# A gated linear recurrence layer: value projection 512 columns wide in two phases instead of 256 wide in four

### Which function is being tuned?

```python
def hgrn2_mixer(h, w_in, lb, gnorm_g, w_out):
    proj = h @ w_in
    q, fz, i, g = split(proj)                    # 1024 columns each
    q = silu(q)
    f = lb + (1 - lb) * sigmoid(fz)
    k, logf, v = 1 - f, log(f), i
    # per head, with bcum the running sum of logf:
    #   scores[t, s] = sum_d q[t, d] * exp(bcum[t, d] - bcum[s, d]) * k[s, d]    (s <= t)
    #   o[t] = scores[t] @ v + (q[t] * exp(bcum[t])) @ S
    #   S    = decayed S + (k * decay).T @ v
    o = rmsnorm(o, gnorm_g) * silu(g)
    return o @ w_out

x = x + g1 * rmsnorm(hgrn2_mixer(rmsnorm(x) * (1 + sc1) + sh1, ...), post_mix_g)
x = x + g2 * rmsnorm(conv_ffn(rmsnorm(x) * (1 + sc2) + sh2, ...), post_ffn_g)
```

### Which lines change?

The values are projected four heads at a time (`HALF` = 4), in two phases of eight token tiles, each matmul 512 columns wide. A slab of value weights now holds two of the eight input tiles for four heads, and it is waited for when its first tile is used. The new TensorE order is `f` 0 to 3, values 0, `f` 4 to 7, `q`, values 1, `g`. Keys of heads 0 to 3 are turned between half token tiles of the first phase, those of 4 to 7 between halves of the forget projections and between `q` tiles. The levels stand between half token tiles of the second phase. The product of the first row with the state waits until the state is copied out and then uses its place in the bank; `outputs(2)` and `outputs(3)` move into the gate tiles. To make room, `scores` lies in the space of `k_all` and is zeroed later, the level masks are made in the space of `s_full` after the hidden states are split, and the sums of the modulation (`some_ada`) are placed elsewhere between VectorE's steps.

```diff
+    HALF = H // 2
+    PHASES = H // HALF
...
-        v_ring = sb("v_ring", [P, 4, 2 * P], F32, recur)
+        v_ring = sb("v_ring", [P, 4, HALF * P], F32, recur)
...
-        G_ORDER = [6, 7, 0, 1, 2, 3, 4, 5]
...
+        G_ORDER = list(range(H))
+        stream = []
+        for p in range(PHASES):
+            some = range(HALF * p, HALF * (p + 1))
+            stream += [("f", h) for h in some] + [("v", n) for n in some]
+        stream += [("q", h) for h in range(H)] + [("g", h) for h in G_ORDER]
...
+            value_phase(0, {0: [keys(1, 0), keys(1, 1), lambda: sigmoid_f(3)], 1: [keys(2, 0), keys(2, 1)],
+                            2: [keys(3, 0), keys(3, 1)],
+                            6: [lambda: split_hi(("f", 4)), lambda: split_hi(("f", 5)), lambda: split_hi(("f", 6))]})
...
             split_lo(("v", 0))
             split_lo(("v", 1))
+            split_lo(("v", 2))
             forget(1)
+            split_lo(("v", 3))
+            forget(2)
+            forget(3)
+            some_ada(12)
             split_lo(("f", 4))
...
             for n in range(1, LEVELS + 1):
                 take_level(n)
-                some_ada(1)
-                if n == 5:
-                    make_state(2)
+                if n >= MASKED:
+                    some_ada(1)
...
                 for k in range(KD):
-                    s = split_at["v", 2 * p + k // (KD // 2)] % SPLIT
-                    at_k = k % (KD // 2) * 2 * P
+                    slab = HALF * p + k // 2
+                    s = split_at["v", slab] % SPLIT
+                    at_k = k % 2 * HALF * P
+                    if i == 0 and k % 2 == 0:
+                        pe.wait_ge(w_lo, split_at["v", slab] + 1)
                     for m, (a, b) in enumerate(PARTS):
-                        last = pe.matmul(ps[:, bank, 0:2 * P], hT[:, a, k, tile * P:(tile + 1) * P],
-                                         w_split[:, s, b, at_k:at_k + 2 * P],
-                                         start=(k == 0 and m == 0), stop=(k == KD - 1 and m == 2))
+                        last = pe.matmul(ps[:, bank, :], hT[:, a, k, tile * P:(tile + 1) * P],
+                                         w_split[:, s, b, at_k:at_k + HALF * P],
+                                         start=(k == 0 and m == 0), stop=(k == KD - 1 and m == 2), skip_group_check=True)
+                    if p == 0 and i == NT - 1 and k % 2 == 1 and k < KD - 1:
+                        last.then_inc(v_w_used, 1)
+                    if k == KD // 2 - 1:
+                        for step in between.get(2 * i, ()):
+                            step()
...
+            def state_rows(p):
+
+                pe.wait_ge(s_copied, p + 1)
+                for u in range(HALF):
+                    last = pe.matmul(ps[:, S_BANK, u * P:(u + 1) * P], kdT[0:1, u, 0, :],
+                                     v_row[:, u * P:(u + 1) * P], start=(u == 0), stop=True, skip_group_check=True)
+                last.then_inc(row_made, 1)
...
+            values(0, {0: [keys(0, 0)], 1: [keys(0, 1)], 2: [keys(1, 0)], 3: [keys(1, 1)], 4: [keys(2, 0)], 5: [keys(2, 1)],
+                       6: [keys(3, 0)], 7: [keys(3, 1)]},
+                   {3: [0], 4: [1], 5: [2, 3], 6: [4, 5], 7: [6]})
+            forget_half(4, 0, 2)
+            state_rows(0)
+            forget_half(4, 1)
+            forget_half(5, 0, 3)
+            forget_half(5, 1)
+            turn_keys(4, 0)
+            forget_half(6, 0, 4)
+            turn_keys(4, 1)
+            forget_half(6, 1)
+            turn_keys(5, 0)
+            forget_half(7, 0, 5)
+            turn_keys(5, 1)
+            forget_half(7, 1)
...
                 own_tile("q", h, Q_PLACE[h], h_own)
+                if h in (0, 1):
+                    turn_keys(6, h)
+                if h in (4, 6):
+                    turn_keys(7, h // 2 - 2)
             pe.wait_ge(q_made, 2)
...
+            steps = {n + 1: [lambda n=n: level(n)] for n in range(1, LEVELS + 1)}
+            steps |= {10: [lambda: outputs(0)], 11: [lambda: mean_o(0), lambda: outputs(1)], 13: [lambda: mean_o(1)]}
+            values(1, steps, {i: [i - 1] for i in range(1, NT)})
+
+            pe.wait_ge(v_copied, NT * PHASES)
             for i, h in enumerate(G_ORDER):
...
+                if i == 1:
+                    state_rows(1)
+                if i in (3, 4):
+                    outputs(i - 1)
+                if i in (4, 6):
+                    mean_o(i // 2)
                 own_tile("g", h, G_PLACE[h], h_own)
...
-    w_i = w_in[:, 2 * D:3 * D].reshape(2, D_TILES // 2, P, D_TILES // 2, 2 * P)
+    w_i = w_in[:, 2 * D:3 * D].reshape(D_TILES // 2, 2, P, 2, D // 2)
```

More of the change, by code:

```diff
@@ L165, in hybrid_layer @@
         sig_small = decay
-        o_sq = k_all[:, 0, 0:2 * OWN]
-        o_root = k_all[:, 1, 0:2 * OWN]
-        o_inv = k_all[:, 1, 2 * OWN:4 * OWN]
+        k_flat = k_all[:, :, :].rearrange("p a t -> p (a t)")
+        scores = k_flat[:, 0:H * P].rearrange("p (h t) -> p h t", t=P)
+        o_sq = k_flat[:, H * P:H * P + 2 * OWN]
+        o_root = k_flat[:, H * P + 2 * OWN:H * P + 4 * OWN]
+        level_mask = s_full[:, 0:3, :].rearrange("p h t -> p (h t)")[:, 0:MASKED * P // 2].rearrange("p (n t) -> p n t", t=P // 2)
         ffn = ExitStack()
@@ L227, in hybrid_layer @@
         own_copied = sem("own_copied")
+        rest_made = sem("rest_made")
         masks_made = sem("masks_made")
@@ L245, in hybrid_layer @@
         v_copied = sem("v_copied")
+        v_w_used = sem("v_w_used")
         v_used = sem("v_used")
+        row_made = sem("row_made")
         s_copied = sem("s_copied")
@@ L317, in hybrid_layer @@
         LAG = 4
+        SUMS_BEFORE = 23
         WARM, BETWEEN, BEHIND = 10, 5, 8
@@ L497, in _ @@
                 copy_own(u)
-            pool.memset(not_first[:, :], 1.0)
-            link(pool.memset(level_mask[:, :, :], 1.0))
+            link(pool.memset(not_first[:, :], 1.0))
             link(pool.affine_select(out=not_first[:, :], in_=not_first[:, :], compare_op=ALU.not_equal, fill=0.0, base=0,
                                     pattern=[[0, 1]], channel_multiplier=1))
+            pool.wait_ge(vec_in, 16)
+            pool.tensor_tensor(rest[:, :], not_first[:, :], valid_sb[:, 1:2], ALU.mult).then_inc(rest_made, 1)
+            pool.wait_ge(h_split, len(UNITS))
+            pool.memset(cell_scores[:, :, :], 0.0)
+            link(pool.memset(level_mask, 1.0))
             for j in range(MASKED):
@@ L515, in _ @@
                 rows = slice(c * CELL, (c + 1) * CELL)
[L516 to L524, removed]
+                pool.tensor_copy(own_ident[rows, :], ident[rows, rows])
+                last = pool.tensor_copy(own_mask[rows, :, :], level_mask[rows, :, c * CELL // 2:(c + 1) * CELL // 2])
+            last.then_inc(masks_made, 1)
             for m in range(STARTS, len(ada_items)):
+                if m == STARTS + SUMS_BEFORE + ADA:
+                    pool.wait_ge(keys_turned, 2 * H)
+                    pool.memset(scores, 0.0).then_inc(scores_zero, 1)
                 if m >= STARTS + ADA:
@@ L641, in copy_values @@
                 if n == 0:
-                    sa.wait_ge(masks_made, 1)
+                    sa.wait_ge(rest_made, 1)
                 if tile == 1:
-                    sa.activation(v_row[:, :], ps[0:1, V_BANK[n % 2], 0:2 * P], ACT.Copy, scale=valid_sb[0:1, 1:2])
-                sa.activation(dst, ps[:, V_BANK[n % 2], 0:2 * P], ACT.Copy,
+                    if p > 0:
+                        sa.wait_ge(row_made, p)
+                    sa.activation(v_row[:, :], ps[0:1, V_BANK[n % 2], :], ACT.Copy, scale=valid_sb[0:1, 1:2])
+                sa.activation(dst, ps[:, V_BANK[n % 2], :], ACT.Copy,
                               scale=rest[:, :] if tile == 1 else valid_sb[:, tile:tile + 1]).then_inc(v_copied, 1)
@@ L679, in value_phase @@
                         step()
-                copy_state(p)
             def keys(h, part):
                 return lambda: copy_keys(h, part)
[L685 to L689, removed]
+            split_hi(("f", 3))
+            sigmoid_f(0)
+            split_hi(("v", 0))
+            split_hi(("v", 1))
             split_hi(("v", 2))
+            sigmoid_f(1)
+            split_hi(("v", 3))
+            copy_keys(0, 0)
+            sigmoid_f(2)
+            copy_keys(0, 1)
+            value_phase(0, {0: [keys(1, 0), keys(1, 1), lambda: sigmoid_f(3)], 1: [keys(2, 0), keys(2, 1)],
+                            2: [keys(3, 0), keys(3, 1)],
+                            6: [lambda: split_hi(("f", 4)), lambda: split_hi(("f", 5)), lambda: split_hi(("f", 6))]})
+            split_hi(("f", 7))
+            copy_state(0)
             sigmoid_f(4)
-            split_hi(("v", 3))
-            split_hi(("f", 6))
+            split_hi(("v", 4))
+            copy_keys(4, 0)
             sigmoid_f(5)
-            split_hi(("f", 7))
-            value_phase(1, {1: [keys(4, 0)], 2: [keys(4, 1)], 4: [keys(5, 0)], 5: [keys(5, 1)]})
```

(100 more changed lines are left out.)

63 lines of the change are left out of this document (11 added, 52 removed).

### What did one profiled run look like?

The page is one execution under the profiler, slowest core; times in us unless marked ns, Lnnn a source line. Parts: engine busy times, 40 slices in busy tenths (PEclk is TensorE's granted clock), DMA queues, the critical chain, the costliest instruction groups (busy, mean ns, idle before and its releaser), DMA issues.

```text
span 446.1 us, 7781 instructions; the slowest of 8 cores (440.7 to 446.1 us)
## 1 busy us (share of the span) xinstructions
PE 423.2 (95%) x3158; PEld 389.8 (87%) x3158; DVE 281.2 (63%) x543; ACT 156.5 (35%) x265; POOL 65.3 (15%) x111
## 2 busy tenths in 40 slices
PE   5879689999999999999999999999899999999994
PEld 2857568899989998899999999999699999999993
DVE  1988996897239524664475533253578776777675
ACT  5664863243222222013211113120365344444443
POOL 2603888401001100000000000000000000000000
PEclk9988899999999999998888888888888899999998
DMA  7996851455706745279242110799954999999601
GB/s 204 321 335 216 271 177 47 134 188 164 211 12 186 222 159 163 74 221 313 90 136 97 47 48 1 225 308 338 340 206 152 289 334 330 316 309 327 209 1 48
DMA packets 23942, 86.65 MB, mean 194 GB/s; under 512 B 2657, under 2 KB 2785, under 8 KB 23906
## 3 DMA queue, kind: packets, MB, share of 16 engines
q1 hardware_dynamic: 19298, 69.37, 48.2%
q0 software_dynamic: 4608, 16.78, 11.9%
HBM read 85.62 MB, written 0.52 MB: 193 GB/s over the span
## 4 chain that ended last, share of the span: by engine, by line
PE 43%; issue 42%; DVE 7%; ACT 1%; DVEq 0%; POOLq 0%; POOL 0%; ACTq 0%
PE ps L1323 18%; PE ps L1287 15%; PE ps L1364 3%; DVE hT L887 3%; PE ps L1339 2%; DVE ada_first L845 2%; PE ps L1264 1%; ACT h_f L569 1%; PE ps L1393 1%; ACT hT L573 1%; DVE hT L886 0%; PE ps L1344 0%; PE ps L1381 0%; DVE ada_raw L845 0%; DVE w_split L868 0%
## 5 line engine op out<-in xcount | busy, mean ns | idle before, releaser
L1323 PE MATMUL ps<-w_split,hT 128*128 128x256 f32 x768 | 104.9, 297 | 0.0
L1287 PE MATMUL ps<-hT,w_split 128*128 128x512 f32 x384 | 93.3, 402 | 9.1 <-DVE hT L887 8.2
L1323 PEld LDWEIGHTS ps<-w_split,hT 128*128 128x128 f32 x768 | 99.5, 206 | 0.6
L1287 PEld LDWEIGHTS ps<-hT,w_split 128*128 128x128 f32 x384 | 73.5, 194 | 26.8 <-DVE hT L887 10.1
L1552 PEld LDWEIGHTS ps<-h,ffn_w 128*128 128x128 f32 x672 | 81.9, 199 | 1.5
L1552 PE MATMUL ps<-h,ffn_w 128*128 128x130 f32 x672 | 82.1, 283 | 0.0
L845 DVE SCALAR_TENSOR_TENSOR ada_raw<-ada_raw,cond 128x1024 f32<-128x1024 f32 x32 | 38.5, 1223 | 8.4 <-DMA ada_raw<-ada 8.1
L529 POOL DMA_DIRECT2D ada_raw<-ada x32 | 17.6, 550 | 158.3 <-DVE ada_raw L845 158.3
L646 ACT ACTIVATE v_ring<-ps,vec 128x256 f32<-128x256 f32 x24 | 11.4, 473 | 74.1 <-PE ps L1323 74.1
L1562 PE MATMUL ps<-wd_split,act_split 128*128 128x512 f32 x132 | 35.6, 410 | 0.0
L781 ACT ACTIVATE conv<-ps,vec 128x128 f32<-128x128 f32 x42 | 19.2, 457 | 42.0 <-PE ps L1552 41.9
(11 more groups left out here) (181 smaller groups left out, 514.0 us busy)
## 6 DMA issues: line engine op xcount, KB each, us to landing
ffn_w<-w_up SPq DMA_DIRECT2D x44, 512.0 KB, 7.2
ada_raw<-ada POOLq DMA_DIRECT2D x32, 512.0 KB, 5.9
ffn_w<-w_down SPq DMA_DIRECT2D x22, 512.0 KB, 8.4
ada_first<-ada SPq DMA_DIRECT2D x16, 512.0 KB, 10.8
x_sb<-x SPq DMA_DIRECT2D x8, 512.0 KB, 10.0
raw<-w_f SPq DMA_DIRECT2D x8, 512.0 KB, 11.1
raw<-w_i SPq DMA_DIRECT2D x8, 512.0 KB, 6.5
raw<-w_q SPq DMA_DIRECT2D x8, 512.0 KB, 4.7
```

What stands on the lines that cost most here:

```text
L1287: last = pe.matmul(ps[:, 2 * F_BANKS[h] + half, :], w_split[:, s, a, k * P:(k + 1) * P], hT[:, b, k, half * BANK:(half + 1) * BANK], start ...
L1323: last = pe.matmul(ps[:, bank, 0:2 * P], hT[:, a, k, tile * P:(tile + 1) * P], w_split[:, s, b, at_k:at_k + 2 * P], start=(k == 0 and m == ...
```

### How fast was the old version?

| | |
|---|---|
| median of 3 runs | 450.2 us (448.84 to 450.56) |
| the profiled execution | 447.83 us |
| its span, slowest core (all cores) | 446.1 us (440.7 to 446.1) |
| TensorE matmul busy | 423.2 us, 95% |
| TensorE weight load busy | 389.8 us, 87% |
| VectorE busy | 281.2 us, 63% |
| ScalarE busy | 156.5 us, 35% |
| GpSimd busy | 65.3 us, 15% |

### Did it help?

Slower: a run takes 0.99% more time than it did.

The changed kernel takes 454.7 us (452.57 to 456.73) against 450.2 us (448.84 to 450.56): a ratio of 1.0099, 95% interval 1.0073 to 1.0125. It is slower, by 1.0%, and the time lies above the range of the prediction. All its cores need longer, 447.1 to 450.8 us of span against 440.7 to 446.1 us. On the chip of the first three experiments one die ran 1 to 2% longer than the other in nearly every run, of the kernel before as well, so medians of that chip are compared with each other; single executions with a die at far lower clock (477.65 us of the kernel before and 470.26 us of the narrow one there, 468.95 us of the changed kernel on a third chip) stay in the ranges.

A forecast was written before the change was run, and what follows sets the result against it. TensorE was taken to bound the changed stretch. Savings of 1.3 (width), 1.0 (fewer group changes) and 0.5 (smoother start) less 0.3 us (later norms) made 2.5 us, giving 447.7 us, between 443.5 and 452.5 us.

The forecast's parts named there:

- Width at full clock: First new value phase: two narrow matmuls against a wide one leave 7 ns; 192 wide ones save 1.3 us.
- Width at the throttled clock: Throttled stretch, clock 0.81: narrow matmuls take about 134 ns each, pure column time, so no saving expected.
- Moved work costs nothing: Key transposes, state products, levels and outputs only move on TensorE: same counts, about as many pieces; no cost in the sum.
- Levels and later norms: VectorE: levels come about every 4 us, not waited for; later norms put perhaps 0.3 us back before the output projection.
- The last value split of the first phase: It stands behind a forget step and will be ready just as TensorE asks for it.
- Fewer changes of group and a smoother start: TensorE: 1 us allowed for fewer changes of group, 0.5 us for a smoother start of the first phase.
- The way to slower that was named: Denser forget and value matmuls bring the 0.81 clock 22 us earlier: 5 us, about 453 us; slower by over 0.5%: 0.15.

The follow-up runs named there:

- the first three experiments: Changed kernel with last value slab split early, 444.4 us; kernel before with fifth query load held, 461.1 us; early-split kernel with narrow value matmuls, 449.3 us.
- the narrow one: Changed kernel with last value slab split early, each 512-column value matmul made as two of 256 columns: 449.3 us (446.49 to 470.26).

### Why was the prediction wrong?

The forecast was 447.7 us, between 443.5 and 452.5 us; the changed kernel takes 454.7 us against 450.2 us. The step that failed is the one that put the moved loads at nothing: the sum has no term for a wait of TensorE in the query tiles, and there it stood still for 5.2 to 7.2 us.

**What cost the time.** The main cause is a wait of TensorE inside the query tiles, 5.2 to 7.2 us on every core, for the load of the fifth query slab. All weight slabs land in one ring of five slots. That load can start only when the last value slab, whose slot it takes, is split, and VectorE did that split behind the forget step of the last head. With this split alone put ahead of the sigmoid and the forget step (called the mended kernel from here on), the wait fell to at most 0.8 us and the time to 444.4 us: 10.3 us less than the changed kernel, and 5.8 us less than the 450.2 us of before. On a third chip the changed kernel took 456.5 us, with the kernel before at 449.9 us. The kernel before with nothing but that query load held took 461.1 us, 10.9 us more than without the hold, a part of which can be clock. From the first value matmul to the output projection the kernel before took 200.0 to 200.7 us on the die that was at full clock, the changed kernel 205.3 to 207.9 us and the mended one 196.3 to 199.4 us. Of the 10.3 us, the traces show where most went. The stretch of the query tiles, 23.7 to 25.2 us in the changed kernel, is 16.0 to 17.8 us in the mended one: the wait, and about 1.8 us for one tile that ran at clock 0.50 after it (3.69 instead of 1.95 us). On one die another 1.8 us went in the value stretch that follows (from 62.2 to 60.4 us), where the changed kernel was at a granted clock of 0.81 for some 10 us. On the other die that stretch gained 1 us or less. The remaining one to three microseconds are not assigned, and part of them can be the chip, since the two kernels did not run on the same one.

**Width at full clock: right in sign, too small.** The forecast was 7 ns for each pair of narrow matmuls, 1.3 us in the first phase. With the width alone taken back in the mended kernel, the stretch from the first value matmul to the first query tile grew from 99.7 to 101.8 us, 2.1 us. Over an uninterrupted tile of 24 wide matmuls the difference is 0.28 us, 12 ns for each pair. The forecast took the cost of a narrow matmul from the first group of a phase, where 48 take 5.92 us. Elsewhere 48 of them take 5.99 us at the full clock, in the kernel before as well (core 4):

```profile
235.87 5.99 PE L1323 MATMUL ps<-w_split,hT 128*128 128x256 f32 x48
```

With that row a narrow one costs 120 ns and not 117 ns, and a pair leaves 13 ns and not 7 ns.

**Width at the throttled clock: nothing expected, 2.0 us measured, but under another condition.** The second phase was taken to run at 0.81. In the mended kernel it ran at or near 1.00, and there the width saved 2.0 us (62.4 against 60.4 us). What it would save at 0.81 no run measures directly, but "nothing" was too low. In the run with the query load held, core 2 was at 0.81 before the queries, and 96 forget matmuls of 512 columns took 25.30 us there, from their start to that of the next group:

```profile
123.77 25.48 PE L1289 MATMUL ps<-hT,w_split 128*128 128x512 f32 x96
```

That is 263.5 ns each. In the kernel before, 48 narrow ones at 0.81 took 6.60 us by the same count, 137.5 ns each, so a pair costs 11.5 ns more than a wide one. The forecast called their 134 ns the pure column time of that clock and did not set a wide matmul beside it. In all, the width alone is worth 4.1 to 4.9 us in the medians (444.4 us against 449.3 us, or 448.45 us without one execution at far lower clock), where the forecast had 1.3 us.

**Moved work costs nothing: the step that failed.** The forecast said that key turns, state products, levels and outputs only move, and asked of matmuls whether their own split or decay products would be ready. That held: neither levels nor value tiles nor turns waited. The change also put all value slabs in front of the query slabs, and what this does to the ring behind them was given no term. Before, the fifth query load took the slot of a slab that was split by 171.7 us, 18 us ahead of the first query tile; after, it waits for a slab whose split stands last in VectorE's queue of that stage and ends at 196.7 us, 10 us into the query tiles (core 1 of each). The late split was harmless for its own matmuls, which came 15 us and more later, and harmful for a load that only shares its slot. The wait cost more than the whole gain.

**Levels and later norms.** The levels were forecast about every 4 us with no wait for them. They came every 3.7 to 4.8 us, and TensorE waited for none; nor was there a wait ahead of the output projection. The last value split of the first phase did come in time.

**Fewer changes of group and a smoother start: 1.5 us forecast, no gain found.** These two allowances, 1.0 and 0.5 us, were the larger part of the forecast gain of 2.5 us, and they had no row behind them. With the width taken back in the mended kernel, so that only the order differs from the kernel before, the stretch from the first value matmul to the first query tile took 101.9 us on six cores against 101.4 us, and had taken in about 0.6 us of key turns. Between forget and value matmuls TensorE has no idle time in the changed kernel, and has none in the kernel before either. So of the mended kernel's gain of 5.8 us over the kernel before, where 2.5 us were forecast, 4.1 to 4.9 us are width; for the rest no part is shown.

**The way to slower that was named: not the main cause.** It was that a denser row of matmuls brings the 0.81 level earlier, for 5 us. Its price happens to give about the measured time, but by another mechanism. The clock did move on one die: the second value phase ran near 1.00 and the feed-forward part mostly at 0.81 to 0.93, so on one core the last stretch took 126.0 instead of 117.0 us and the value stretch 62.2 instead of 76.0 us. But the mended kernel also throttles in the feed-forward part and is 10 us faster, and the mean clock of this die was 0.922 before and 0.926 after. On the other die the mean fell from 0.935 to 0.922. There, on core 4, the query tiles took 24.0 instead of 14.4 us, the values 62.1 instead of 67.4 us, the gate tiles 20.7 instead of 17.1 us, and all that follows 150.2 instead of 151.4 us. So behind the gate tiles this core lost nothing. In the gate tiles it was at 0.92 instead of 1.00, and they took in other work; these two parts of the 3.6 us were not separated.

### What carries over to other kernels?

When slabs are reordered in a stream that shares one ring, list for every load the slab whose slot it takes and what frees that slot, not only for every matmul the slab that it needs; a consumer that is late but harmless for its own data can stop an unrelated load as many places on as the ring has slots. A slot that is freed behind a long step in another engine's queue, while that engine idles just before the step, is the place to look first: here two lines moved were worth 10.3 us. Look at what a term of a sum rests on: 1.5 us that no row stood behind were not found. Compare kernels stretch by stretch only together with the granted clock, since the throttled time can move from one stage to another: here one stage looked 14 us better and another 9 us worse.

### What was not expected of the hardware?

- After 7 us without work, TensorE's next tile runs at a granted clock of 0.50: 3.69 us instead of 1.95 us. With filler matmuls in the gap it takes 1.95 us, but the filler was longer than the gap and the kernel no faster.
- The throttled stretch (0.81) is not tied to a stage. On the two dies of one execution of the kernel before it lies from 200 to 350 us on one and from 300 us to the end on the other; in the changed kernel both have it mostly after 290 us, with short dips before it, the longest between 190 and 230 us.
- Two matmuls of 256 columns against one of 512 with the same stationary data cost 5% more even without a wait: 5.84 against 5.56 us a tile at clock 1.00. At 0.81 the rows of forget and narrow value matmuls are 11.5 ns apart for each pair, about as at 1.00.
